# Other pairs of expert weights in shared buffers, loads in order of use, and a last w2 load cut in two

## The edit

The pairs that share a buffer become (1, 0) with (3, 1) and (1, 1) with (3, 2), where each bracket is (expert of the step, part). Loads go out in the order of use, except in the first two steps, where `NEXT` lists the step and the unit: two loads of the second step go out ahead of the two `SECOND` loads of the first. The w2 of expert 3 of each step comes as two loads of 1 MB, one for each half of the output columns; w2 is packed with these halves apart for all experts. In the last step of a layer, `down` and `scatter` of expert 3 run for one half and then for the other; in other steps `down` waits for each half by itself. The waits of layer 1's first weight loads follow the new places.

```diff
--- before.py
+++ after.py
@@ -39,14 +39,16 @@
 
 ORDER = [(e, part) for e in range(GROUP) for part in range(3)]
 
-FIRST = [(0, 0), (0, 1), (0, 2), (1, 0), (1, 1), (1, 2), (2, 0), (2, 1), (3, 1), (3, 2), (2, 2), (3, 0)]
-
-LATER = [(0, 0), (1, 0), (1, 1), (0, 1), (1, 2), (0, 2), (2, 0), (2, 1), (2, 2), (3, 0), (3, 1), (3, 2)]
-
-PLACES = {(0, 0): 0, (0, 1): 1, (2, 2): 1, (0, 2): 2, (3, 0): 2, (2, 0): 3, (2, 1): 4, (3, 1): 5, (3, 2): 6,
-          (1, 0): RING, (1, 1): RING + 1, (1, 2): RING + 2}
-SHARED = {(0, 1): (2, 2), (2, 2): (0, 1), (0, 2): (3, 0), (3, 0): (0, 2)}
-SECOND = ((2, 2), (3, 0))
+FIRST = [(0, 0), (0, 1), (0, 2), (1, 0), (1, 1), (1, 2), (2, 0), (2, 1), (2, 2), (3, 0)]
+
+NEXT = [(1, (0, 0)), (1, (0, 1)), (0, (3, 1)), (0, (3, 2)), (1, (0, 2)), (1, (1, 2)), (1, (2, 0)), (1, (1, 0)), (1, (2, 1)),
+        (1, (1, 1)), (1, (2, 2)), (1, (3, 0)), (1, (3, 1)), (1, (3, 2))]
+
+PLACES = {(0, 0): 0, (0, 1): 1, (0, 2): 2, (2, 0): 3, (2, 1): 4, (2, 2): 5, (3, 0): 6,
+          (1, 0): RING, (3, 1): RING, (1, 1): RING + 1, (3, 2): RING + 1, (1, 2): RING + 2}
+SPLIT = (3, 2)
+SHARED = {(1, 0): (3, 1), (3, 1): (1, 0), (1, 1): (3, 2), (3, 2): (1, 1)}
+SECOND = ((3, 1), (3, 2))
 
 C_ID, C_M3, C_STRICT, C_ADM, C_CS, C_IOTA, C_THR = 0, 128, 512, 640, 1152, 1280, 1312
 C_END = 1328
@@ -258,6 +260,7 @@
         full = [[sem(f"full{l}_{s}") for s in range(RING + EXTRA)] for l in range(2)]
         mixed = [sem("mixed0")]
         used = [sem(f"used{l}") for l in range(2)]
+        second_half = [sem(f"second_half{l}") for l in range(2)]
 
         var_ok, root_ok, xn_ok, hT_ps, hT_v, hT_a = (sem(n) for n in ("var_ok", "root_ok", "xn_ok", "hT_ps", "hT_v", "hT_a"))
         sq_ok, rms_ok = sem("sq_ok"), sem("rms_ok")
@@ -340,8 +343,14 @@
 
             def moe_unit(layer, x_, part, e):
 
-                sp.dma_start(moe_memory(layer, x_, part), moew[layer, bass.ds(e, 1), part, :, :].rearrange("e p c -> (e p) c")) \
-                    .then_inc(full[layer][moe_slot(layer, x_, part)], 16)
+                src = moew[layer, bass.ds(e, 1), part, :, :].rearrange("e p c -> (e p) c")
+                dst = moe_memory(layer, x_, part)
+                arrived = full[layer][moe_slot(layer, x_, part)]
+                if (x_, part) == SPLIT:
+                    sp.dma_start(dst[:, 0:UNIT // 2], src[:, 0:UNIT // 2]).then_inc(arrived, 16)
+                    sp.dma_start(dst[:, UNIT // 2:UNIT], src[:, UNIT // 2:UNIT]).then_inc(second_half[layer], 16)
+                else:
+                    sp.dma_start(dst, src).then_inc(arrived, 16)
 
             for t in range(NT):
                 sp.dma_start(x[:, t, :], A["x"][0, P * t:P * t + P, :]).then_inc(in_x[t], 16)
@@ -353,23 +362,28 @@
                         sp.wait_ge(*emptied(layer, v - RING))
                     elif layer == 1:
 
-                        sp.wait_ge(used[0], last_step * STEP_UNITS + finished(*((0, 0), (2, 2), (3, 0), (2, 0), (2, 1), (3, 1), (3, 2))[v]))
+                        sp.wait_ge(used[0], last_step * STEP_UNITS + finished(*((0, 0), (0, 1), (0, 2), (2, 0), (2, 1), (2, 2), (3, 0))[v]))
                     mix_unit(layer, v)
                 for e, part in FIRST:
                     place = PLACES[e, part]
-                    if (e, part) in SECOND:
-                        sp.wait_ge(used[layer], finished(*SHARED[e, part]))
-                    elif place < RING - 1:
+                    if place < RING - 1:
                         sp.wait_ge(*emptied(layer, MIX_UNITS[layer] - RING + place))
                     elif place == RING - 1:
                         sp.wait_ge(*((mo_acc[0], NT), (o_ps, 8))[layer])
                     else:
                         sp.wait_ge(*(((on_ok, 1),) * EXTRA, ((lm_ok, SSM_H), (sq_in, 16), (sa_ps, SSM_G)))[layer][place - RING])
                     moe_unit(layer, e, part, e)
+                for step, (e, part) in NEXT:
+
+                    if (e, part) in SECOND:
+                        sp.wait_ge(used[layer], step * STEP_UNITS + finished(*SHARED[e, part]))
+                    else:
+                        sp.wait_ge(used[layer], finished(*SHARED.get((e, part), (e, part))))
+                    moe_unit(layer, e, part, step * GROUP + e)
                 sp.wait_ge(rt_ok, layer + 1)
                 last_step = sp.value_load(rounds[0:1, 2 + layer:3 + layer], min_val=NGROUPS - 1, max_val=ROUNDS * NGROUPS - 1)
-                with sp.Fori(0, last_step) as i:
-                    for e, part in LATER:
+                with sp.Fori(1, last_step) as i:
+                    for e, part in ORDER:
 
                         if (e, part) in SECOND:
                             sp.wait_ge(used[layer], (i + 1) * STEP_UNITS + finished(*SHARED[e, part]))
@@ -653,24 +667,27 @@
                             pe.wait_ge(m["yv_ok"], i * 4 + e)
                         tr(bank[6][:, 0:P], he[:, e % 2, :], ident).then_inc(m["ht_ps"], 1)
 
-                    def down(e):
+                    def down(e, parts=(0, 1)):
 
                         first, more = moe_full(layer, e, 2)
-                        pe.wait_ge(full[layer][moe_slot(layer, e, 2)], i * more + first)
-                        pe.wait_ge(m["ht_ok"], i * 4 + e + 1)
-                        if e:
-                            pe.wait_ge(m["ya_ok"], i * 4 + e)
-                        w = moe_memory(layer, e, 2).rearrange("p (k n) -> p k n", k=4)
-                        for h in range(2):
+                        if 0 in parts:
+                            pe.wait_ge(full[layer][moe_slot(layer, e, 2)], i * more + first)
+                            pe.wait_ge(m["ht_ok"], i * 4 + e + 1)
+                            if e:
+                                pe.wait_ge(m["ya_ok"], i * 4 + e)
+                        w = moe_memory(layer, e, 2).rearrange("p (h k n) -> p h k n", h=2, k=4)
+                        for h in parts:
+                            if h and (e, 2) == SPLIT:
+                                pe.wait_ge(second_half[layer], 16 * i + 16)
                             for j in range(4):
                                 last = mm(bank[6 + h][32 * j:32 * j + 32, :], heT[:, e % 2, CAP * j:CAP * j + CAP],
-                                          w[:, j, 512 * h:512 * h + 512], start=True, stop=True)
+                                          w[:, h, j, :], start=True, stop=True)
                             last.then_inc(*((m["dh_ps"], 1), (used[layer], 1))[h])
 
-                    def scatter(e):
+                    def scatter(e, parts=(0, 1)):
 
                         closed = end and e == GROUP - 1
-                        for h in range(2):
+                        for h in parts:
                             pe.wait_ge(m[("yv_ok", "ya_ok")[h]], i * 4 + e + 1)
                             for t in range(NT):
                                 last = mm(bank[2 * t + h][:, :], pgT[:, e, t, :], ys[:, e % 2, 512 * h:512 * h + 512], start=False, stop=closed)
@@ -690,8 +707,11 @@
                     turn(0); down(0)
                     up(1, 0); up(1, 1); scatter(0); turn(1); down(1)
                     up(2, 0); up(2, 1); scatter(1); turn(2); down(2)
-                    up(3, 0); scatter(2); up(3, 1); turn(3); down(3)
-                    scatter(3)
+                    up(3, 0); scatter(2); up(3, 1); turn(3)
+                    if end:
+                        down(3, (0,)); scatter(3, (0,)); down(3, (1,)); scatter(3, (1,))
+                    else:
+                        down(3); scatter(3)
                 step(0, False)
                 pe.wait_ge(rt_ok, layer + 1)
                 last_step = pe.value_load(rounds[0:1, 2 + layer:3 + layer], min_val=NGROUPS - 1, max_val=ROUNDS * NGROUPS - 1)
@@ -1798,7 +1818,7 @@
     units = np.empty((layers, experts, 3, P, UNIT), np.float32)
     for i, w in enumerate((w1, w3)):
         units[:, :, 0:2, :, 2048 * i:2048 * i + 2048] = w.reshape(layers, experts, P, 2, 2048).transpose(0, 1, 3, 2, 4)
-    units[:, :, 2] = w2.reshape(layers, experts, 2, P, 2048).transpose(0, 1, 3, 2, 4).reshape(layers, experts, P, UNIT)
+    units[:, :, 2] = w2.reshape(layers, experts, 2, P, 2, 2, 512).transpose(0, 1, 3, 5, 2, 4, 6).reshape(layers, experts, P, UNIT)
     return units
```

## The program it belongs to

```python
def hier_moe(h, wg, bg, we, be, w1, w3, w2):
    B, S, D = h.shape
    t = h.reshape(-1, D)
    T = t.shape[0]
    gprob = jax.nn.softmax((t @ wg).astype(jnp.float32) + bg.astype(jnp.float32), axis=-1)
    gval, gidx = lax.top_k(gprob, 1)
    elog = ((t @ we).astype(jnp.float32) + be.astype(jnp.float32)).reshape(T, MOE_GROUPS, MOE_PER_GROUP)
    elog = jnp.take_along_axis(elog, gidx[:, :, None], axis=1)[:, 0]
    eprob = jax.nn.softmax(elog, axis=-1)
    ev, ei = lax.top_k(eprob, MOE_TOPK)
    ev = ev / jnp.sum(ev, axis=-1, keepdims=True)
    weight = gval * ev
    flat = gidx * MOE_PER_GROUP + ei
    gate = jnp.sum(jax.nn.one_hot(flat, MOE_EXPERTS, dtype=jnp.float32) * weight[..., None], axis=1)
    y = jnp.zeros((T, D), jnp.float32)
    for e in range(MOE_EXPERTS):
        he = jax.nn.silu(t @ w1[e]) * (t @ w3[e])
        y = y + gate[:, e:e + 1] * (he @ w2[e]).astype(jnp.float32)
    return y.reshape(B, S, D).astype(h.dtype)

def reference(x, mix_norm, ffn_norm, ev_w_in, hg_lb_logits, hg_out_norm, at_q_norm, at_k_norm,
              ev_w_out, od_w_in, od_conv_w, od_conv_b, od_dt_bias, od_A_log, od_D, od_out_norm,
              od_w_out, moe_wg, moe_bg, moe_we, moe_be, moe_w1, moe_w3, moe_w2):
    pos = jnp.arange(x.shape[1], dtype=jnp.int32)
    lbs = jnp.cumsum(jax.nn.softmax(hg_lb_logits.astype(jnp.float32), axis=0), axis=0)
    for layer in range(DEPTH):
        i = layer // 2
        h = rmsnorm(x, mix_norm[layer])
        if layer % 2 == 0:
            x = x + even_mixer(h, ev_w_in[i], lbs[i], hg_out_norm[i], at_q_norm[i], at_k_norm[i],
                               ev_w_out[i], pos)
        else:
            x = x + odd_mixer(h, od_w_in[i], od_conv_w[i], od_conv_b[i], od_dt_bias[i], od_A_log[i],
                              od_D[i], od_out_norm[i], od_w_out[i])
        h = rmsnorm(x, ffn_norm[layer])
        x = x + hier_moe(h, moe_wg[layer], moe_bg[layer], moe_we[layer], moe_be[layer],
                         moe_w1[layer], moe_w3[layer], moe_w2[layer])
    return x
```

## Where the time went without the edit

| | |
|---|---|
| time, median of 3 runs | 1362.52 us (1360.86 to 1363.04) |
| the profiled execution: its own time, its span | 1361.73 us, 1359.4 us |
| TensorE (PE) busy | 1152.9 us, 85% of the span |
| granted TensorE clock, mean | 0.94 |
| DMA traffic over the span | 453.68 MB, mean 334 GB/s |
| matmuls of `up` (L646) waiting for a load into `ring` | 40.8 us in 12 waits, the longest 4.5 us |
| matmuls of `down` (L666) waiting for a load into `ring` | 66.2 us in 12 waits, the longest 6.7 us |
| expert loads | 144 into `ring`, 48 into the extra buffers, 2048 KB each |

### One profiled run, no edit

The page is one execution under the profiler, slowest core; times in us unless marked ns, Lnnn a source line. Parts: engine busy times, 40 slices in busy tenths (PEclk is TensorE's granted clock), DMA queues, the critical chain, the costliest instruction groups (busy, mean ns, idle before and its releaser), DMA issues.

```text
span 1359.4 us, 19798 instructions
## 1 busy us (share of the span) xinstructions
PE 1152.9 (85%) x8335; PEld 647.1 (48%) x8337; DVE 371.7 (27%) x954; ACT 226.7 (17%) x452; POOL 22.8 (2%) x28
## 2 busy tenths in 40 slices
PE   6898698897876969687999999989888696877868
PEld 3575555443433434243687776454443343433333
DVE  3447613111111111111656643351210111101111
ACT  2224312000000000000233354021100000000000
POOL 0012100000000000000000000000000000000000
PEclk9999899998988979798999999999998897979889
DMA  9720094999999999999952234638999999999996
GB/s 394 293 83 1 17 415 179 428 426 429 429 428 430 427 431 427 430 427 427 424 196 83 104 124 180 253 124 342 429 428 428 430 427 430 428 429 428 429 428 288
DMA packets 32445, 453.68 MB, mean 334 GB/s; under 512 B 3600, under 2 KB 3728, under 8 KB 5008
## 3 DMA queue, kind: packets, MB, share of 16 engines
q1 hardware_dynamic: 32256, 452.51, 79.5%
q10 hardware_dynamic: 144, 0.52, 0.1%
HBM read 451.97 MB, written 1.05 MB: 333 GB/s over the span
## 4 chain that ended last, share of the span: by engine, by line
PE 60%; DMA 29%; DVE 6%; ACT 2%; issue 2%; SPq 0%; DVEq 0%
DMA ring<-in_moe_units 29%; PE bank L646 13%; PE bank L676 11%; PE bank L729 9%; PE bank L666 9%; PE bank L423 4%; PE bank L843 4%; PE bank L573 2%; PE bank L431 1%; PE bank L800 1%; PE bank L626 1%; PE bank L787 1%; DMA con<-in_con 1%; PE bank L654 0%; PE bank L512 0%
## 5 line engine op out<-in xcount | busy, mean ns | idle before, releaser
L646 PE MATMUL bank<-ring,xT 128*32 128x256 f32 x3072 | 205.3, 411 | 50.2 <-DMA ring<-in_moe_units 40.8
L676 PE MATMUL bank<-hT,pgT 128*128 128x512 f32 x512 | 236.9, 606 | 0.0
L666 PE MATMUL bank<-ring,heT 128*32 128x512 f32 x768 | 112.3, 709 | 81.9 <-DMA ring<-in_moe_units 66.2
L646 PEld LDWEIGHTS bank<-ring,xT 128*32 128x32 f32 x3072 | 108.4, 113 | 145.3 <-issue 51.2
L676 PEld LDWEIGHTS bank<-hT,pgT 128*128 128x128 f32 x512 | 92.1, 190 | 126.3 <-issue 112.7
L729 PE MATMUL bank<-h,ring 128*128 128x256 f32 x576 | 130.4, 382 | 0.0
L1484 DVE TENSOR_TENSOR he<-sg,bank 128x128 f32<-128x128 f32 x64 | 18.5, 288 | 362.4 <-ACT sg L1023 362.4
L729 PEld LDWEIGHTS bank<-h,ring 128*128 128x128 f32 x576 | 107.5, 190 | 18.4 <-issue 5.1
L1029 ACT ACTIVATE hT<-bank 128x512 f32<-128x512 f32 x64 | 38.2, 597 | 370.2 <-PE bank L666 370.2
L666 PEld LDWEIGHTS bank<-ring,heT 128*32 128x32 f32 x768 | 25.1, 121 | 131.9 <-DMA ring<-in_moe_units 69.1
L1494 DVE COPY hT<-bank 128x512 f32<-128x512 f32 x64 | 44.3, 692 | 150.1 <-PE bank L666 150.1
(11 more groups left out here) (299 smaller groups left out, 930.5 us busy)
## 6 DMA issues: line engine op xcount, KB each, us to landing
ring<-in_moe_units SPq DMA_DIRECT2D x144, 2048.0 KB, 23.9
extra<-in_moe_units SPq DMA_DIRECT2D x48, 2048.0 KB, 30.0
ring<-in_od_in_units SPq DMA_DIRECT2D x10, 2048.0 KB, 17.0
ring<-in_ev_in_units SPq DMA_DIRECT2D x6, 2048.0 KB, 23.7
ring<-in_od_out_units SPq DMA_DIRECT2D x4, 2048.0 KB, 7.9
ring<-in_ev_out_units SPq DMA_DIRECT2D x2, 2048.0 KB, 15.3
x<-in_x SPq DMA_DIRECT2D x2, 512.0 KB, 5.3
out<-x SPq DMA_DIRECT2D x4, 256.0 KB, 2.0
```

Of the source, the lines that this page charges most:

```text
L646: last = mm(bank[4 + e % 2][32 * j:32 * j + 32, 0:256], xT[:, 4 * part + k, CAP * e:CAP * e + CAP], w[:, k, :, 256 * (j // 2) + j % 2:256 ...
L666: last = mm(bank[6 + h][32 * j:32 * j + 32, :], heT[:, e % 2, CAP * j:CAP * j + CAP], w[:, j, 512 * h:512 * h + 512], start=True, stop=True)
L676: last = mm(bank[2 * t + h][:, :], pgT[:, e, t, :], ys[:, e % 2, 512 * h:512 * h + 512], start=False, stop=closed)
```

## Expected

The weight stream was taken as the limit while experts run; an earlier restart (3.3 us) and a shorter tail (4 us) gave 7.3 us per layer, 14.6 for two: 1348 us, range 1341 to 1356.

## Measured

About level: a run takes 0.47% less time than it did.

The changed kernel takes 1354.82 us (median of 8 runs, 1354.4 to 1358.7) against 1362.03 us for the kernel before, timed beside it (8 runs). The ratio is 0.9953, 95% interval 0.9942 to 0.9963: about 6.4 us faster by ratio (7.2 by medians), where 14.6 us were forecast. The profiled execution took 1356.72 us with a span of 1354.9.

A forecast was written before the change was run, and what follows sets the result against it.

The forecast's parts named there:

- the restart: After the ten early loads, the eleventh waits for the first `up`, 4.8 us earlier; less 1.5 for gaps, 3.3 us per layer.
- What bounds the kernel: While experts run, the weight stream at 424 to 431 GB/s is the limit; reordering loads inside it is worth nothing by itself.
- layer 1's first weights have room: Between the layers, layer 1's first weights have room for the 7.3 us per layer that was forecast.
- The tail: Behind the last load's landing, 5 to 7.5 us of work to the last `scatter` instead of 10.2: 4 us per layer.
- The strongest way to the other side: Many short waits keep TensorE's clock low: a step takes 70 us, the end comes near 1490; chance of slower 0.05.

## Afterwards

### Why the prediction was right in direction and wrong in size

**The main cause.** The change is 6.4 us faster (ratio 0.9953, 0.9942 to 0.9963) because the load stream restarts earlier (4.2 us by ratio) and because with the new pairs and the order of use TensorE ends nearer behind the stream (3.8 us); it is not 10 us faster because the last step's expert 3 is worked off in two halves. With that one thing put back, `down` and `scatter` whole and all else as changed, the kernel took 1350.89 us against 1355.88 for the change itself on the same chip, ratio 0.9927 (0.9916 to 0.9939) against 0.9954 (0.9941 to 0.9967). Of the 8.2 us by which the forecast of 14.6 was too large, the halves are 3.7 by ratio, the restart 2.4 (4.2 instead of 6.6), and the rest, about 2 by difference, is a tail that even without halves is longer than forecast (7.8 us behind the stream instead of 6.2); each of these is known to about 2 us.

**What bounds the kernel: right.** The forecast was that the stream of 2 MB loads is the limit while the experts run, and that the order inside it is worth nothing by itself. After the change full slices still show 423 to 430 GB/s (414 in the one in which layer 0's experts end). With the new pairs and order but the later restart, the queue moved 167.45 and 167.48 MB in the first 400 us of the two layers, against 167.47 and 167.50 before: the order is worth nothing to the stream. What it is worth lies in the tail.

**The restart, forecast 3.3 us per layer: right in the stream, smaller at the end.** The queue now starts behind the first `up` instead of the second, 4.8 us earlier; 1.5 us were taken off for gaps. The windows show about 1.5 us lost in gaps (332 GB/s of 428 in the 4 us to 232, for one). With the restart alone put back to the later place, the stream was 1.40 MB behind after 400 us in either layer, 3.3 us at 428 GB/s, as forecast. (Against the kernel before, the change was 2.7 to 2.9 us ahead; its cut loads cost the stream 0.4 us or a little more.) But the kernel lost only 4.2 us by ratio, 2.1 per layer, and the second load of expert 2 in the last step released TensorE 2.4 and 2.3 us later. Where the other microsecond per layer goes, between the bytes and the release, stays open. That the new pairs are needed for this was not foreseen: with the old pairs and order, the earlier restart alone brought 2.9 us by ratio, because the sixth load then waited for a buffer until 245.4 us and the queue fell to 258 and 311 GB/s for two windows. That layer 1's first weights have room for the earlier end of layer 0 held: between the experts of the two layers (from the last `scatter` of the first to the first `up` of the second) lie 259.7 to 259.8 us in every profile.

**The tail, forecast 4 us per layer: this step failed.** The end was to come 5 to 7.5 us behind the stream's end instead of 10.2, 6.2 in the middle. It came 9.7 us behind it in layer 1, and 9.3 in a second profile of the change. The forecast had TensorE keep up until expert 3, so that behind the last landing little more than the work on the second half was left. But when the stream ended, at about 1342.0 us, TensorE was still in expert 3's second `up` (1340.61 to 1342.63). Three parts of that term were mis-sized:

- The halves. They were counted as hidden behind the landing of the second half. But TensorE was not waiting for that half. It was working off what stands behind expert 3's first load: `up`, a 3.7 us `scatter` of expert 2, `up`, `turn`, and then `down` and `scatter`, 16.7 us, while the two loads behind it need 9.8. In such a chain the `scatter` of each half waits 0.8 us for its own copy out of the accumulator, which in the whole form is hidden behind the other half's matmuls: 7.63 us instead of 5.57. Three of the six layer ends worked off in halves also had a half `scatter` at a granted clock of about 0.50, 3.41 to 3.68 us instead of 1.98, and none of six worked off whole and without a wait for a load; that the gaps are the cause is not shown. With `down` and `scatter` put back whole, the end came 7.8 us behind the stream.
- The landing. A load was taken to land when its share of the bytes had gone by. In the second profile of the change TensorE was released for expert 3's first load at 1333.69 us, when 3.0 MB of the 4.2 MB behind that load were still to come by the windows; 1.2 MB of them had already been moved. That is 2.7 us later than its share of the bytes. The Trainium skill, page "DMA: Bandwidth & Descriptors", section "Why a DMA increments its semaphore by 16 and not by 1", says that a load's engines finish independently and that only the full count means that all data has landed; the trace is in line with it, with 20 GB/s still trickling in the last 2 us of the stream, but it does not show the engines one by one.
- The small steps between `up` and `down` (`silu`, product, transpose, copy): 1.5 us from the end of the last `up` to the start of `down`. The forecast's list of the work behind the last landing (half a `down`, a copy, half a `scatter`) has none of them.

**What the tail did bring.** The new pairs and the order of use alone, with w2 as one load, expert 3 whole and the later restart, took 1357.85 us, ratio 0.9972 (0.9962 to 0.9983): 3.8 us, with the end 7.4 us behind the stream in layer 1, where before it was 10.3. In layer 0 of that profile nothing was gained, with the last `down` and `scatter` behind a wait at the lower clock, and its 11 runs spread from 1354.75 to 1361.17 us. Cutting the load, with TensorE's work left whole, takes away a wait of 1.14 and 1.08 us in front of the last `down`; in the time that is 1.9 us by ratio, not clear of the noise.

**The strongest way to the other side, a lower clock from many short waits, did not come true.** The waits for loads did become short and many (20 and 22 of `up`, none over 2.9 us, where `down` had waits of up to 6.7), and some matmuls behind them ran at the lower of the two levels for part or all of their time, `up` at 2.56 to 3.6 us instead of 2.02. But the mean granted clock rose from 0.94 to 0.97. That rise is not where the gain comes from: TensorE was busy for 1152.9 us before and 1153.3 us after. The Trainium skill, page "TensorE: Matmul & The Clock Gate", section "What's actually happening", describes the full clock as what activity releases from a throttled default; the traces agree in that the long waits before `down` were the surer way to lose it: before, all 12 `down`s behind a wait for a load (4.95 to 6.7 us) took 3.26 to 3.64 us instead of 1.92, while after the change more than half of the 42 waited `up`s still took 2.0 to 2.1.

### What to carry to other kernels

Working by halves on a last load cut in two pays only if the engine is waiting for the second half when it lands. Follow the engine's work back from the end to the last wait for a load, add it up, copies and small steps included, and compare it with the loads that still follow; if the work is longer, shorten the work, and do not cut it into dependent pieces: here that cost 2.06 us of copy waits and lost overlap per layer. A queue that is restarted earlier is worth only what the next buffer waits let through: follow each load behind it to the moment that its buffer comes free.

### What the runs showed of the hardware

A load in a full queue released its user some 2.7 us after its bytes' turn in the stream: 3.0 MB were still to come when the load with 4.2 MB behind it released TensorE, at 428 GB/s with several loads in flight. Cutting one 2 MB load of each step in two moved 0.15 to 0.18 MB less in the first 400 us of a layer (168.79 and 168.73 MB against 168.94 and 168.91). And TensorE's granted clock fell to 0.50 behind gaps of only 0.43 to 0.81 us in the last expert of a layer, for one half `scatter` of 3.4 to 3.7 us, in three of six layer ends and not in the other three with the same gaps.
